# The ring of transposed expert weights moves to another buffer and is first filled ahead of the gate matrix

## The chip, the core and the metric

The kernel runs on one core of a Trainium2 chip. The metric is the device time of one launch in microseconds (us); lower is better. The core has five engines with an instruction queue each: PE (TensorE, matrix products), DVE (VectorE), ACT (ScalarE), POOL (GpSimd) and SP (SyncE, which here only issues transfers). Each works through its queue in order and waits on semaphores. Transfers between memory and the on-chip buffers are issued from the queues of SP, ACT and POOL.

## What is computed

One layer of a streaming encoder on 1152 rows (9 tiles of 128): two attention-like branches, a merge, and then a PEER layer, which is where the change lies. Each row scores 128 x 128 single-neuron experts in 8 heads and takes the best 16 of each head:

```python
def peer(x, w_pq, sub_keys, expert_u, expert_v):
    ...
        q = (xi @ w_pq).reshape(P_BLOCK, P_HEADS, 2, P_HALF)
        s = jnp.einsum('thpd,hpkd->thpk', q, sub_keys).astype(jnp.float32)
        sv, si = lax.top_k(s, P_TOPK)
        ...
        fv, fi = lax.top_k(cand, P_TOPK)
        eidx = jnp.take_along_axis(cidx, fi, axis=-1)
        g = jax.nn.softmax(fv, axis=-1)
        act = jax.nn.gelu(jnp.einsum('thkd,td->thk', expert_u[eidx], xi).astype(jnp.float32), approximate=False)
        return jnp.einsum('thk,thkd->td', (g * act).astype(xi.dtype), expert_v[eidx])
```

All arrays are float32; `expert_u` and `expert_v` are 16384 x 1024 each, 64 MB each.

## The kernel before

The early phases (modulation, projections, attention on the first tiles) end about 950 us into the launch. From there `phase_experts` runs everything else at once, in two streams that share the engines.

**The gathered rows.** Six of the nine tiles are done by gathering expert rows. A unit is one tile and one head, 48 in all. For each unit POOL gathers 16 rows of `expert_u` and 16 of `expert_v` for every one of the 128 partitions (L2570): one gather is 128 x 1024 floats, 512 KB, and goes into `expert_rows`, a ring of 12 places. DVE takes 16 dot products of the u rows (`dots`, L2801), ACT takes the gelu (L2647), DVE multiplies it with the softmax gate (`weights`, L2871) and accumulates the 16 v rows (`acc`, L2819). A place of the ring comes free when DVE has used it. DVE also chooses the experts of a unit two units ahead (`choose`), and the last unit of a tile closes the tile's sum.

**The side work.** Beside the rows run, dealt out piece by piece ("beats") between the row instructions, the projections, attention and merge of the other tiles, and at last the three dense tiles 3, 4 and 5. These three don't gather. Their 24 (tile, head) picks are turned to one-hot form, and PE builds a gate matrix (the `gates` beats: DVE writes one-hot tiles at L2232 and L2235, PE multiplies at L2259, ACT copies out at L2184 into `stage`, which lies over all of `branchT`, and stores it to `gate_rows` in memory at L2188, 12 stores in all). Then 128 dense steps (`expert` beats) follow, one for each of 128 groups of experts: PE forms the hidden values from `uT` (`hidden`, L2270), ACT takes gelu (L2214), DVE multiplies with the gate (`vector_step`, L2244), PE mixes with `vj` (`mixed`, L2279), two steps behind the hidden ones.

**Buffers of the dense steps.** `uT` and `vj` are rings of four steps, 512 KB a step, both laid into `branchT`, side by side; `stage` lies over both. The gate comes back from `gate_rows` into `keep`, four steps in one load of 768 KB. `W`, the gelu's output, lies at the front of the buffer `side` (columns 0 to 1535). `side` has 6672 columns and holds the weight rings of the earlier beats.

**The order.** `side_beats` deals the beats to the half units. Each beat has a cost of PE time and a cost of DVE time; the beats fill a half until its budget of 25.5 us of PE (plus the DVE costs) is spent. SP, ACT and DVE each write their instructions in that order: the two lists of unit n stand on ACT before and after the gelu of unit n+1, and on DVE among the dots of unit n+1 and the accumulations of unit n. ACT fills the rings: when its last copy of the gate matrix is done, `scalar_gates` waits for the stores and then issues u, v of steps 0 to 3 and the gate's first two loads; afterwards each step's gelu issues the next loads.

Of the kernel before, what the change touches and what calls it, by code (L numbers as in the profile page):

```python
# [13 lines left out]
D = 1024  # L14
KD = D // P
# [23 lines left out]
class Steps:  # L39


    def __init__(self, eng, sem, base=0):
        self.eng, self.sem, self.base, self.n = eng, sem, base, 0
# [2098 lines left out]
class Dense:  # L2142
# [5 lines left out]
    def __init__(self, nc, io, m, side, ps, keep, tok, hT, branchT, ident, gate_rows):  # L2148
        self.io, self.ps, self.ident, self.gate_rows, self.tok = io, ps, ident, gate_rows, tok
        self.h2T = hT[:, :, DENSE[0] * P:(DENSE[-1] + 1) * P]  # L2150
        flat = branchT[:, :, :].rearrange("p b t -> p (b t)")
        self.uT = flat[:, 0:4 * D].rearrange("p (s k i) -> p s k i", s=4, k=KD)
        self.vj = flat[:, 4 * D:8 * D].rearrange("p (s d) -> p s d", s=4)
        self.stage = flat[:, 0:8 * D].rearrange("p (s j t) -> p s j t", s=2, j=PK)
        self.W = side[:, 0:4 * TC].rearrange("p (s t) -> p s t", s=4)
        G = 2 * 12 * JG * 32
        over = keep[:, 0:G]
        self.gate = over.rearrange("p (s u j t) -> p s u j t", s=2, u=12, j=JG)
        self.one = [keep[:, at:at + 1024].rearrange("p (c t i) -> p c t i", c=2, t=4) for at in (0, 1024, 2048, G + 9 * P)]
        self.dT = keep[:, G:G + 9 * P].rearrange("p (d c t) -> p d c t", d=3, c=3)  # L2160
        self.iota = m.sb("iota128", [P, 2, PK])
        self.iota_loaded = m.sem("iota128_loaded")
        self.tok_ready, self.tok_turned, self.dT_ready = m.sem("tok_ready"), m.sem("tok_turned"), m.sem("dT_ready")
        self.one_ready, self.one_scaled = m.sem("one_ready"), m.sem("one_scaled")
        self.g_psum, self.g_taken = m.sem("g_psum"), m.sem("g_taken")
        self.stage_stored = m.sems("stage_stored", 2)
        self.uT_loaded, self.vj_loaded = m.sems("uT_loaded", 4), m.sems("vj_loaded", 4)
        self.gate_loaded = m.sems("gate_loaded", 2)
        self.h_psum, self.act_ready, self.w_ready = m.sem("h_psum"), m.sem("act_ready"), m.sem("w_ready")
        self.y_psum = m.sem("y_psum")  # L2170

    def scalar_turned(self, act):
        for d in range(3):
            act.wait_ge(self.tok_turned, d + 1)
            act.activation(self.dT[:, d].rearrange("p c t -> p (c t)"), self.ps[:, 4 + d, 0:3 * P], ACT.Copy).then_inc(self.dT_ready, 1)  # L2175

    def scalar_gates(self, act, pair):
# [13 lines left out]
            return  # L2191
        for s in range(2):
            act.wait_ge(self.stage_stored[s], self.GROUPS // 16 * 16)
        for e in range(4):
            self.load_u(act, e)
            self.load_v(act, e)
        for g in range(2):
            self.load_gate(act, g)

    def load_u(self, act, e):  # L2200
        act.dma_start(self.uT[:, e % 4], self.io["expert_uT"][e]).then_inc(self.uT_loaded[e % 4], 16)
# [92 lines left out]
def side_beats():  # L2294
# [3 lines left out]
    beats = [("block", n, 9.0, 0.5, 1) for n in range(Project.BLOCKS)] + [("row", n, 7.5, 0.6, 1) for n in range(Project.ROWS)]  # L2298
# [23 lines left out]
            beats[start:] = mixed  # L2322
    early = len(beats)
    beats += [("turned", 0, 3, 0, 0)] + [("gates", b, 5.0, 4.3, 2) for b in range(Dense.GROUPS // 2)]
    beats += [("expert", e, 11.2, 0.6, 1) for e in range(PK)]
    halves = [[] for _ in range(2 * UNITS + 1)]
    n, spent, end = 0, 0.0, HALF
# [722 lines left out]
```

## Time and profile before

| what | us |
|---|---|
| median of 3 runs | 4363.56 (4359.86 to 4365.23) |
| the profiled execution | 4371.27 |
| its span in the trace | 4369.4 |
| DVE busy in the span | 3099.9 (71%) |
| PE busy | 3400.2 (78%) |
| POOL busy | 1825.7 (42%) |
| moved by the transfers | 1224.53 MB, 280 GB/s on average |

The averages run over stages with different limits. The page cuts the span into 40 slices of about 109 us; the gate matrix is built in slices 24 and 25 and the dense steps run in slices 26 to 39 (counted from 1). Within such a stage three things are read: how busy each engine is, how busy the transfers are, and which wait ends last. The transfers' share is the mean over 16 engines and can read slightly above 1 where records overlap.

### The profile page before, as it was taken

The page shows a single profiled execution, that of the slowest core. Times are in us where ns is not written, and L with a number is a line of the kernel's source. Part 1 is how long each engine was busy: PE and PEld are TensorE (multiplying, and loading weights), DVE is VectorE, ACT ScalarE, POOL GpSimd, SP SyncE. Part 2 cuts the span into 40 slices and gives each one's busy share as a digit, 9 for nine tenths or more (in the row PEclk, how much of TensorE's full clock was granted, in tenths as well). Part 3 has the DMA queues.
Part 4 walks back from the last instruction along what each step waited for, and adds up shares of the span by engine and source line. Part 5 has one row for each costly group of instructions (what it writes and reads, how often), then busy time and mean ns, then how long its engine had stood idle before and what let it go on. Part 6 is the DMA issues. An engine that isn't in the chain of part 4 may idle for free.

```text
span 4369.4 us, 36478 instructions
## 1 busy us (share of the span) xinstructions
PE 3400.2 (78%) x11284; PEld 1990.7 (46%) x11284; DVE 3099.9 (71%) x6059; ACT 790.8 (18%) x1362; POOL 1825.7 (42%) x1558
## 2 busy tenths in 40 slices
PE   5766849878878397783898666898998989889880
PEld 2434445545446254452454455444444444444440
DVE  1143130156788888886689899788888888888896
ACT  1141020124113211232121244110000001101000
POOL 0000000045555566621223322566666666666674
PEclk8877979989999698895899777999999999999995
DMA  6201113288898899955777765999999999999996
GB/s 276 73 23 63 39 60 108 99 326 301 318 315 286 279 383 364 364 180 170 231 238 256 238 181 179 377 409 409 408 403 398 409 405 399 410 393 409 409 399 225
DMA packets 456964, 1224.53 MB, mean 280 GB/s; under 512 B 41189, under 2 KB 185973, under 8 KB 454717
## 3 DMA queue, kind: packets, MB, share of 16 engines
q0 software_dynamic: 221184, 805.40, 49.0%
q1 hardware_dynamic: 129040, 205.62, 13.5%
q10 hardware_dynamic: 106560, 211.35, 12.9%
q8 instruction: 84, 1.38, 0.1%
q14 instruction: 96, 0.78, 0.0%
HBM read 1159.89 MB, written 62.33 MB: 280 GB/s over the span
## 4 chain that ended last, share of the span: by engine, by line
DVE 26%; PE 22%; DMA 20%; issue 9%; POOL 4%; ACT 3%; SPq 1%; ACTq 0%; DVEq 0%; POOLq 0%
DMA expert_rows<-in_expert_u,expert_index 10%; PE ps_all L1960 10%; DVE expert_rows L2801 9%; POOL expert_rows L2570 4%; DMA expert_rows<-in_expert_v,expert_index 3%; DVE acc L2819 3%; PE ps_all L1159 2%; DVE keep L2232 2%; PE ps_all L1983 2%; DMA hT<-in_w_blk 2%; PE ps_all L1147 1%; PE ps_all L1409 1%; DMA x_rows<-side 1%; PE ps_all L1372 1%; DMA score_rows<-side 1%
## 5 line engine op out<-in xcount | busy, mean ns | idle before, releaser
L2570 POOL DMA_INDIRECT expert_rows<-in_expert_u,expert_index x768 | 891.4, 1161 | 1093.0 <-DVE acc L2819 407.4
L2570 POOL DMA_INDIRECT expert_rows<-in_expert_v,expert_index x768 | 922.8, 1202 | 816.1 <-DVE dots L2801 471.8
L2819 DVE SCALAR_TENSOR_TENSOR acc<-expert_rows,weights,acc 128x1024 f32<-128x1024 f32 x756 | 943.4, 1287 | 128.1 <-DMA expert_rows<-in_expert_v,expert_index 125.2
L2801 DVE CUSTOM_DVE_ANT_0 expert_rows<-expert_rows,h_rows_sb 128x1024 f32<-128x1024 f32 x768 | 916.5, 1221 | 75.3 <-DMA expert_rows<-in_expert_u,expert_index 66.8
L2279 PE MATMUL ps_all<-branchT,side 128*128 128x512 f32 x1536 | 732.3, 629 | 136.4 <-DVE side L2244 134.3
L2270 PE MATMUL ps_all<-hT,branchT 128*128 128x384 f32 x2048 | 682.6, 487 | 13.7 <-DMA branchT<-in_expert_uT 13.7
L1960 PE MATMUL ps_all<-hT,side 128*128 128x384 f32 x1600 | 551.5, 502 | 57.2 <-ACT hT L2041 18.5
L2279 PEld LDWEIGHTS ps_all<-branchT,side 128*128 128x128 f32 x1536 | 304.6, 202 | 525.3 <-issue 340.4
L2270 PEld LDWEIGHTS ps_all<-hT,branchT 128*128 128x128 f32 x2048 | 389.8, 190 | 312.3 <-issue 74.8
L1960 PEld LDWEIGHTS ps_all<-hT,side 128*128 128x128 f32 x1600 | 311.5, 196 | 279.1 <-ACT hT L2041 19.1
L2259 PE MATMUL ps_all<-keep 128*128 128x128 f32 x768 | 147.1, 361 | 82.8 <-DVE keep L2232 53.3
L2214 ACT ACTIVATE side<-ps_all 128x384 f32<-128x384 f32 x128 | 60.3, 490 | 758.5 <-PE ps_all L2270 758.0
L1147 PE MATMUL ps_all<-hT 128*128 128x320 f32 x512 | 154.3, 464 | 51.8 <-DMA hT<-in_w_blk 45.2
L2259 PEld LDWEIGHTS ps_all<-keep 128*128 128x128 f32 x768 | 132.2, 260 | 97.9 <-DVE keep L2232 91.5
L2647 ACT ACTIVATE gelu<-dots 128x16 f32<-128x16 f32 x48 | 10.3, 216 | 795.9 <-DVE dots L2801 791.1
L1147 PEld LDWEIGHTS ps_all<-hT 128*128 128x128 f32 x512 | 104.1, 205 | 100.7 <-DMA hT<-in_w_blk 48.8
L572 POOL COPY sel_pair<-keep 128x256 f32 x4 | 1.6, 400 | 345.9 <-POOLq L68 276.3
L1983 PE MATMUL ps_all<-branchT,side 128*128 128x384 f32 x384 | 131.7, 486 | 0.0
L2184 ACT ACTIVATE branchT<-ps_all 128x512 f32<-128x512 f32 x96 | 102.0, 1064 | 123.7 <-PE ps_all L2259 123.0
L2232 DVE TENSOR_TENSOR keep<-keep,iota 128x1024 f32<-128x1024 f32 x96 | 117.0, 1219 | 9.7 <-ACT keep L2175 9.7
L2093 DVE TENSOR_TENSOR side<-ps_all,side 128x384 f32<-128x384 f32 x48 | 26.6, 554 | 135.4 <-PE ps_all L1983 133.1
L1983 PEld LDWEIGHTS ps_all<-branchT,side 128*128 128x128 f32 x384 | 73.0, 190 | 50.9
(384 smaller groups left out, 3831.9 us busy)
## 6 DMA issues: line engine op xcount, KB each, us to landing
branchT<-in_expert_uT ACTq DMA_DIRECT2D x128, 512.0 KB, 7.2
branchT<-in_expert_vj ACTq DMA_DIRECT2D x128, 512.0 KB, 9.7
side<-in_w_blk SPq DMA_DIRECT2D x60, 512.0 KB, 5.5
w_mod_ring<-in_w_mod SPq DMA_DIRECT2D x12, 2048.0 KB, 17.3
gate_rows<-branchT ACTq DMA_DIRECT2D x12, 2048.0 KB, 10.4
keep<-gate_rows ACTq DMA_DIRECT2D x32, 768.0 KB, 12.6
side<-in_w_oT SPq DMA_DIRECT2D x24, 512.0 KB, 4.3
side<-in_w_pqT SPq DMA_DIRECT2D x24, 512.0 KB, 5.9
```

Of the source, the lines that this page charges most:

```text
L1147: mm = pe.matmul(ps[:, 2 * (n % 2) + c, 0:self.HALF], self.w[n % 3][:, k, :], hT[:, k, TC + c * self.HALF:TC + (c + 1) * self.HALF], start ...
L1159: mm = pe.matmul(ps[:, 6 + n % 2, :], hT[:, k, TC + t * P:TC + (t + 1) * P], self.wr[r % 2][:, k, :], start=(k == 0), stop=(k == KD - 1))
L1960: mm = pe.matmul(ps[:, n % 4, 0:TC], self.w[:, n % WEIGHTS, k, :], src(k), start=(k == 0), stop=(k == KD - 1))
L1983: mm = pe.matmul(ps[:, 4 + m % 4, 0:TC], self.wp[:, m % 4, k, :], branchT[:, 4 * (m % 2) + k, self.cols], start=(k == 0), stop=(k == 3))
L2184: act.activation(self.stage[:, u % 2, :, 4 * at:4 * at + 4].rearrange("p j t -> p t j"), self.ps[:, b % 4, :].rearrange("p (t j) -> p t j" ...
L2232: dve.tensor_tensor(own, self.dT[:, d, 0:2, t:t + 4].unsqueeze(3).to_broadcast([P, 2, 4, PK]), self.iota[:, :, :].unsqueeze(2).to_broadcas ...
L2259: mm = pe.matmul(ps[:, b % 4, n * PK:(n + 1) * PK], self.one[b % 4][:, 0, n, :], self.one[b % 4][:, 1, n, :], start=True, stop=True)
L2270: mm = pe.matmul(ps[:, e % 2, 0:TC], self.uT[:, e % 4, k, :], self.h2T[:, k, :], start=(k == 0), stop=(k == KD - 1))
L2279: mm = pe.matmul(ps[:, 2 + 2 * d + c, :], self.W[:, e % 4, d * P:(d + 1) * P], self.vj[:, e % 4, c * 512:(c + 1) * 512], start=(e == 0), s ...
L2570: pool.indirect_dma_start(rows[:, r % ROWS, :], None, io[table], bass.IndirectOffsetOnAxis(ap=eidx[:, q % 3, k:k + 1], axis=0)).then_inc(r ...
L2801: dve.tensor_tensor_reduce(rows[:, r % ROWS, :], rows[:, r % ROWS, :], h2[:, :], 1.0, 0.0, ALU.mult, ALU.add, dot[:, j, k:k + 1]).then_inc ...
L2819: dve.scalar_tensor_tensor(own, rows[:, r % ROWS, :], wgt[:, j, k:k + 1], own, ALU.mult, ALU.add).then_inc(row_used, 1)
```

## The change

Three things. The ring `uT` moves from the front of `branchT` to columns 2048 to 6143 of `side`, where neither `stage` nor `W` lies. Its first four loads are issued at the front of `scalar_turned`, before the gate matrix is built; behind the last store of the gate matrix now only the first gate load, the four v loads and the second gate load are issued, in this order. And `side_beats` gets a beat without instructions, `reloaded`, of 16 us of PE time between the last `gates` beat and the first `expert` beat, which moves every dense step to a later place in the row work.

```diff
-        self.uT = flat[:, 0:4 * D].rearrange("p (s k i) -> p s k i", s=4, k=KD)
+        self.uT = side[:, 2 * D:6 * D].rearrange("p (s k i) -> p s k i", s=4, k=KD)
...
     def scalar_turned(self, act):
+        for e in range(4):
+            self.load_u(act, e)
         for d in range(3):
...
             act.wait_ge(self.stage_stored[s], self.GROUPS // 16 * 16)
+        self.load_gate(act, 0)
         for e in range(4):
-            self.load_u(act, e)
             self.load_v(act, e)
-        for g in range(2):
-            self.load_gate(act, g)
+        self.load_gate(act, 1)
...
     beats += [("turned", 0, 3, 0, 0)] + [("gates", b, 5.0, 4.3, 2) for b in range(Dense.GROUPS // 2)]
+    beats.append(("reloaded", 0, 16, 0, 0))
     beats += [("expert", e, 11.2, 0.6, 1) for e in range(PK)]
```

ACT, where the picks have been turned and the gate matrix begins (`keep<-ps_all` are the turned picks, `branchT<-ps_all` the first copies of the gate matrix, `gates,gates_sum<-best` the softmax of a gathered unit). Before:

```order
L2647 ACTIVATE gelu<-dots 128x16
L2586 ACT_TABLE_LOAD
L2586 ACTIVATE gates,gates_sum<-best,neg_best 128x16
L2175 ACTIVATE keep<-ps_all 128x384 x3
L2184 ACTIVATE branchT<-ps_all 128x4x128 x8
```

After (its lines are counted in the changed file):

```order
L2649 ACTIVATE gelu<-dots 128x16
L2588 ACT_TABLE_LOAD
L2588 ACTIVATE gates,gates_sum<-best,neg_best 128x16
L2202 DMA side<-in_expert_uT 128x1024 x4
L2177 ACTIVATE keep<-ps_all 128x384 x3
L2186 ACTIVATE branchT<-ps_all 128x4x128 x8
```

The four u loads now stand ahead of the three copies of the turned picks.

ACT, behind the last store of the gate matrix (`gelu<-dots` is the gelu of a gathered unit, `side<-ps_all` that of a dense step). Before, from the last of four u and v pairs on:

```order
L2201 DMA branchT<-in_expert_uT 128x1024
L2204 DMA branchT<-in_expert_vj 128x1024
L2207 DMA keep<-gate_rows 128x1536 x2
L2214 ACT_TABLE_LOAD
L2214 ACTIVATE side<-ps_all 128x384
L2201 DMA branchT<-in_expert_uT 128x1024
L2647 ACTIVATE gelu<-dots 128x16
L2586 ACT_TABLE_LOAD
```

After:

```order
L2190 DMA gate_rows<-branchT 128x32x128
L2208 DMA keep<-gate_rows 128x1536
L2205 DMA branchT<-in_expert_vj 128x1024 x4
L2208 DMA keep<-gate_rows 128x1536
L2649 ACT_TABLE_LOAD
L2649 ACTIVATE gelu<-dots 128x16
L2588 ACT_TABLE_LOAD
L2588 ACTIVATE gates,gates_sum<-best,neg_best 128x16
L2215 ACT_TABLE_LOAD
L2215 ACTIVATE side<-ps_all 128x384
```

The gathered unit's gelu stood behind the first dense step's gelu and stands ahead of it now; four loads are gone from the front, and the gate comes first.

DVE at the same place (`keep<-keep,iota` is the last one-hot tile, `side<-side,keep` a dense step). Before:

```order
L2232 TENSOR_TENSOR keep<-keep,iota 128x1024
L2235 TENSOR_TENSOR keep<-keep 128x512
L2244 TENSOR_TENSOR side<-side,keep 128x384
L2723 RECIPROCAL gates_inv<-gates_sum 128x1
L2725 TENSOR_SCALAR gates<-gates,gates_inv 128x16
L2871 TENSOR_TENSOR weights<-gelu,gates 128x16
L2819 SCALAR_TENSOR_TENSOR acc<-expert_rows,weights,acc 128x1024 x6
```

After:

```order
L2233 TENSOR_TENSOR keep<-keep,iota 128x1024
L2236 TENSOR_TENSOR keep<-keep 128x512
L2725 RECIPROCAL gates_inv<-gates_sum 128x1
L2727 TENSOR_SCALAR gates<-gates,gates_inv 128x16
L2873 TENSOR_TENSOR weights<-gelu,gates 128x16
L2821 SCALAR_TENSOR_TENSOR acc<-expert_rows,weights,acc 128x1024 x8
L2245 TENSOR_TENSOR side<-side,keep 128x384
```

The first dense step moved behind the `weights` of the unit and eight of its accumulations. At the far end, one dense step (the last) moved from ahead of the last 16 dots to behind them; 32 accumulations follow them in both.

## Rows read from the trace of the kernel before

**Rows 1.** The page's 40 slices: transfers' busy share in tenths, and their rate.
```profile
DMA  6201113288898899955777765999999999999996
GB/s 276 73 23 63 39 60 108 99 326 301 318 315 286 279 383 364 364 180 170 231 238 256 238 181 179 377 409 409 408 403 398 409 405 399 410 393 409 409 399 225
```
**Rows 2.** Stretches: us, busy (count) of PE, PEld, DVE, ACT, POOL; PEclk, DMA share, GB/s.
```profile
2510.00:2727.00 217.00, 141.99 (x744) 127.56 (x744) 213.19 (x265) 98.49 (x93) 49.11 (x30) 0.76 0.61 181
2727.60:2738.00 10.40, 0.57 (x6) 0.38 (x4) 0.00 (x0) 1.02 (x1) 0.00 (x0) 0.67 0.72 209
2741.00:2755.00 14.00, 13.15 (x37) 7.73 (x38) 0.85 (x3) 5.35 (x8) 0.00 (x0) 0.86 1.02 411
2755.00:2761.00 6.00, 6.00 (x18) 3.23 (x17) 5.86 (x7) 0.49 (x1) 3.51 (x3) 1.00 0.54 170
2761.00:3255.00 494.00, 458.32 (x1205) 231.39 (x1204) 435.82 (x785) 45.43 (x82) 318.75 (x282) 0.98 1.03 408
```
**Rows 3.** DVE's waits from 2728 us to the end: us in total, times, longest.
```profile
DVE acc L2819 <- DMA expert_rows<-in_expert_v,expert_index: 123.8, 122, 2.2
DVE expert_rows L2801 <- DMA expert_rows<-in_expert_u,expert_index: 48.9, 58, 1.7
DVE side L2244 <- DMA keep<-gate_rows: 27.2, 1, 27.2
```
**Rows 4.** DVE in order of time at the last one-hot tile: start, us, engine, line.
```profile
2726.25 0.69 DVE L2235 TENSOR_TENSOR keep<-keep 128x512 f32<-128x512 f32 x1
2754.11 0.56 DVE L2244 TENSOR_TENSOR side<-side,keep 128x384 f32<-128x384 f32 x1 [27.17 <-DMA keep<-gate_rows]
...
2755.33 4.87 DVE L2819 SCALAR_TENSOR_TENSOR acc<-expert_rows,weights,acc 128x1024 f32<-128x1024 f32 x4
```
**Rows 5.** ACT in order of time over the same stretch (ACTq: its queue issues).
```profile
2729.26 0.37 ACTq L2188 DMA_DIRECT2D gate_rows<-branchT  x1
2738.27 0.35 ACTq L2201 DMA_DIRECT2D branchT<-in_expert_uT  x1
...
2742.16 1.03 ACTq L2207 DMA_DIRECT2D keep<-gate_rows  x2
2743.23 1.28 ACT L2214 ACT_TABLE_LOAD   x1 [13.99 <-issue]
2748.75 0.49 ACT L2214 ACTIVATE side<-ps_all 128x384 f32<-128x384 f32 x1 [4.24 <-PE ps_all L2270]
...
2749.14 0.21 ACT L2647 ACTIVATE gelu<-dots 128x16 f32<-128x16 f32 x1
```
**Rows 6.** POOL's first gather behind the stall.
```profile
2756.89 1.74 POOL L2570 DMA_INDIRECT expert_rows<-in_expert_v,expert_index  x1 [31.72 <-DVE acc L2819]
```
**Rows 7.** ACT, where the gate matrix begins.
```profile
2502.30 1.23 ACT L2175 ACTIVATE keep<-ps_all 128x384 f32<-128x384 f32 x3
```
**Rows 8.** DVE at the same place.
```profile
2502.88 1.23 DVE L2232 TENSOR_TENSOR keep<-keep,iota 128x1024 f32<-128x1024 f32 x1 [9.69 <-ACT keep L2175]
```
**Rows 9.** Stretches, columns as in rows 2: where the transfers' rate falls, and the end.
```profile
3255.00:3325.00 70.00, 58.47 (x148) 28.94 (x147) 62.43 (x109) 9.09 (x16) 45.75 (x41) 0.95 0.99 382
...
3595.00:3615.00 20.00, 18.20 (x45) 8.87 (x44) 19.58 (x35) 4.05 (x7) 12.92 (x11) 0.92 0.90 328
...
3880.00:3900.00 20.00, 17.05 (x44) 8.38 (x43) 19.58 (x37) 4.05 (x7) 13.18 (x12) 0.96 0.90 322
3900.00:4230.00 330.00, 303.81 (x795) 153.03 (x793) 290.63 (x523) 28.73 (x52) 215.83 (x186) 0.97 1.03 409
4230.00:4240.00 10.00, 7.11 (x12) 2.79 (x12) 9.79 (x15) 4.05 (x7) 7.53 (x8) 0.83 0.91 317
```
**Rows 10.** POOL's groups from 4253 to 4321 us: count, busy us, mean ns, idle before.
```profile
L2570 POOL DMA_INDIRECT expert_rows<-in_expert_v,expert_index x32 | 45.1, 1410 | 9.8 <-issue 9.8
L2570 POOL DMA_INDIRECT expert_rows<-in_expert_u,expert_index x7 | 12.2, 1736 | 2.1 <-issue 2.1
```
**Rows 11.** DVE at the end of the 15th unit behind the gate matrix.
```profile
3608.00 0.17 DVE L2871 TENSOR_TENSOR weights<-gelu,gates 128x16 f32<-128x16 f32 x1
```

## The prediction

> **What bounds the kernel now.** Read first the 40 slices [rows 1]: from slice 27 (2839 us) to slice 39 the transfers are busy to nine tenths or more and move about 400 GB/s; in slices 24 and 25, where the gate matrix is built, they are busy to five or six tenths. The stretches say the same more finely [rows 2]: 181 GB/s with DVE busy 213 of 217 us while the gate matrix is built, so that stage is DVE's; then 408 GB/s without a gap for the 494 us from 2761 on, and 409 GB/s still from 3900 to 4230 us [rows 9]. DVE's waits in the dense stage are almost all for gathered rows, 123.8 and 48.9 us in 180 short waits [rows 3]. So the dense stage is bound by bytes, and only what the transfers no longer carry, or the time in which they stand idle, comes off its end.
>
> Between the two stages lies one wait of another kind: 27.2 us of DVE, once, for the gate's first load [rows 3]. Read it in order of time. DVE ends its last one-hot product at 2726.9 and starts the first dense step at 2754.11 [rows 4]. ACT issues the last store of the gate matrix at 2729.26, waits for it until 2738.27, issues ten loads, and the gate's stand last [rows 5]. The ring of 12 rows is full meanwhile, so POOL gathers nothing for 31.7 us [rows 6].
>
> The reader is to see that DVE's 27 us and the transfers' loss are two sizes. From 2741 to 2755 the transfers run at 411 GB/s, loading the rings, though DVE stands [rows 2]. They stand only at both ends: while the store is alone (2727.6 to 2738, share 0.72) and from 2755 to 2761, share 0.54, until POOL's first gathers reach them.
>
> **The change part by part.** *DVE's own path.* After the change the first dense step no longer stands ahead of the row work, but the row work stands behind `weights`, which needs a gelu that ACT reaches only behind the same wait for the store. So the 16 us dealt in do not go into the stall; they sit behind it. ACT resumes at 2738.27 as before; six issues at 0.49 us (eight took from 2738.27 to 2742.16 [rows 5]) take it to 2741.2, the table load of 1.28 to 2742.5, the gelu of 0.21 to 2742.7 and `weights` to about 2743.0. Before, the accumulations began at 2755.33 [rows 4]. DVE gains 12.3 us there. The first dense step follows eight accumulations later (1.22 us each, 4.87 for four [rows 4]), at 2752.8. It needs the gate, now first in line: the loads issued first landed in 3.6 us (PE starts on u of step 0 at 2741.85, 3.58 us behind its issue at 2738.27), the gate's behind all others in 11.9 (2742.16 to 2754.1). That puts it at 2741.9 to 2750.2: in time at both ends. Its cover is these eight accumulations; without them the dense step would wait up to 7 us. The u loads of steps 0 and 1 are no longer waited for at all: PE's first two hidden products go into the store's wait, where PE stands.
>
> *The transfers.* Four u loads of 0.524 MB, 2.1 MB, leave the bound stretch: at 409 GB/s that is 5.1 us. They go to 2502 us, ahead of a stage that moves 181 GB/s, and cost it nothing in bytes. The hole from 2755 to 2761 closes, since the first gather goes out 1.6 us behind the first accumulation's start (2756.89 against 2755.33 [rows 4, 6]), so at 2744.6, while loads still run (3.7 MB from 2739 on, to 2748 at 409 GB/s). It is 6 x (1 - 0.54) = 2.8 us by the share, 6 x (1 - 170/409) = 3.5 by the rate; I take 3.0. At the far end one dense step more stands behind the start of the last unit that has any, so one v load, 0.524 MB or 1.3 us, falls into the end, where the transfers have room. Sum: 5.1 + 3.0 + 1.3 = 9.4 us.
>
> The Trainium skill's page "DMA: Bandwidth & Descriptors", section "Bandwidth", says that transfers from HBM into SBUF are bound by HBM's share of about 358 GB/s. The trace disagrees with 409 GB/s over 494 us [rows 2], and the measurement decides; by the page's figure the moved u loads would be worth 5.9 us, and the sum 0.8 us more.
>
> *The price.* The four issues stand on ACT ahead of the copies of the turned picks, at 2502.30 [rows 7], and DVE waits for just these [rows 8], with PE's transposes done and the whole gate stage, DVE's, queued behind. Four issues at 0.35 to 0.49 us [rows 5] cost 1.4 to 1.9 us, part of which may lie beside the activation ahead of them: I take 1.5, all of it on the path. SP and POOL are not passed. The new beat has no instruction and costs nothing by itself.
>
> *The end.* From 4253 us on POOL sets the pace: it issues 39 gathers in 67.5 us without waiting for DVE (idle only "issue", 2.1 and 9.8 us; 1736 and 1410 ns each [rows 10]). The last 48 rows stand in the same order after the change, except for the one dense step of 0.55 us that now falls between them, where DVE waits for rows anyhow. So the end shifts as a whole. The last dense step, 16 dots later than before, still has 32 gathers of 54.9 us behind it [rows 10], many times what PE needs to mix it.
>
> Sum: 9.4 - 1.5 = 7.9 us. The profiled execution is 4371.27 us, 1.9 outside its span of 4369.4; after, 4363.4. It is 7.7 above the median of the runs, 4363.56, from which the same 7.9 us come off: **4355.7 us**.
>
> **The rivals.** *DVE's lead is kept.* If the row work, not the bytes, decides up to the end, DVE's 12.3 - 1.5 = 10.8 us come through, and with the last hole (4230 to 4240, 10 x (1 - 317/409) = 2.2 us [rows 9]) up to 13: 4350.6 to 4352.8. For it speaks that DVE is busy 9.79 of 10 us from 4230 on [rows 9], so it was not bound by bytes there; against it, 172.7 us of waits for rows in the stage [rows 3].
>
> *The holes move.* The rate falls at four places [rows 9]: 70 x (1 - 382/409) = 4.6 us from 3255 to 3325, 4.0 from 3595 to 3615, 4.3 from 3880 to 3900, and the 2.2 just named; 15.1 together. They lie at the end of units with four dense steps instead of five (the order has five such, units 5, 10, 15, 20 and 26 behind the gate matrix; unit 15 ends at 3608.00 [rows 11], inside its hole; only unit 5 shows none): the ring is full of v rows, DVE is choosing, and no weights are asked for. The deal shifts them to units 2, 7, 12, 18 and 23. If each leaves 4.6, that is 23 instead of 15.1, and the gain is gone: 4363.6. The same mechanism helps if the early ones leave none, as unit 5 did.
>
> *Slower.* It is one mechanism carried further: the short unit 2 comes while the rows are still ahead of the transfers, and if this makes every short unit stop the gathers for more than (15.1 + 7.9 + 8.7) / 5 = 6.3 us, the kernel is slower by over 0.2%, at 4372 or more. No hole of that size is in the trace; the largest is 4.6.
>
> *It does nothing of what it says.* The row work dealt in does stand behind the store's wait, as said; were the loads moved too without effect (the bytes hidden anyway), the 1.5 us of issues would be left: 4365. This goes with the second rival.
>
> **How the numbers follow.** 0.2% of this kernel, 8.7 us, is about what a measurement can tell from no change, so the line of faster is at 4354.8, just beside the forecast. The sum of bytes, 4352.8 to 4359.6 with 4355.7 in it: 0.60, of which 0.25 lies below the line. DVE's lead kept, 4350.6 to 4352.8 or a little under: 0.17. The holes take it back, 4359.6 to 4372: 0.17. Slower: 0.06. So faster 0.25 + 0.17 = 0.42, within 0.2% 0.35 + 0.17 = 0.52, slower 0.06. The range leaves out the lower edge of the first rival and the upper part of the second: 4349.5 to 4361.5.
>
> **What would show it.** The wait of 27.2 us on the gate becomes one of about 16 us ahead of `weights`, for ACT's gelu; accumulations begin 12.3 us earlier against the last one-hot product. The stretch behind it has no hole like 2755 to 2761. DVE's first one-hot product comes 1.5 us later behind the turned picks. DVE's waits for rows grow by some 3 us or more, which is the part of its lead that the bytes take back. The last 16 dots start about 8 us earlier in the span. The forecast is wrong if that lead is there at 2830 us and gone at 4250 (holes), if DVE's waits for rows don't grow (its lead decides), or if the gate lands later than 2752.8.

## The result and the profile after

| | median | runs | against before |
|---|---|---|---|
| before | 4363.56 us | 4353.36 to 4372.47 (7) | |
| after | 4343.34 us | 4335.61 to 4346.88 (7) | 0.9952, 95% interval 0.9940 to 0.9963 |

The change gains about 20 us, 0.5%, which is 12 us more than forecast and 6 below the range. The profiled execution took 4340.38 us (span 4338.5). It lies 30.9 below the one before, profile against profile; 6.3 of that is there already at unit 18, ahead of anything the change touches. That place lay between 2476 and 2493 us in the seventeen profiles of this study, so spans are compared by stretches below.

The page's slices after [rows 1] have 411 to 412 where 409 stood:
```profile
DMA  6201113288898899955767766999999999999997
GB/s 278 73 23 64 40 44 125 95 314 305 324 319 278 278 376 380 370 166 186 231 230 266 254 179 179 344 411 412 398 412 411 398 412 411 400 412 404 405 408 275
```
Stretches after, columns as in rows 2:
```profile
2741.00:2755.00 14.00, 0.83 (x2) 0.56 (x3) 0.94 (x2) 5.34 (x8) 0.00 (x0) 0.50 0.85 320
2755.00:2761.00 6.00, 6.00 (x13) 3.28 (x12) 6.00 (x6) 0.00 (x0) 4.00 (x4) 0.60 1.01 399
2761.00:3255.00 494.00, 457.77 (x1204) 231.15 (x1203) 440.87 (x796) 48.84 (x88) 324.16 (x283) 0.98 1.02 406
3255.00:3325.00 70.00, 64.61 (x175) 32.48 (x173) 59.52 (x99) 6.51 (x12) 45.99 (x41) 1.00 1.03 412
```
The hole from 2755 to 2761 [rows 2] is closed, but a new one stands ahead of it (320 GB/s where 411 was). The one from 3255 to 3325 [rows 9] is gone from its place. DVE at the last one-hot product [rows 4], and the `weights` of units 18, 20 and 46 (of 48, counted from 0), at which the span is cut below:
```profile
2482.36 0.18 DVE L2873 TENSOR_TENSOR weights<-gelu,gates 128x16 f32<-128x16 f32 x1
...
2722.39 0.69 DVE L2236 TENSOR_TENSOR keep<-keep 128x512 f32<-128x512 f32 x1
...
2723.53 0.18 DVE L2873 TENSOR_TENSOR weights<-gelu,gates 128x16 f32<-128x16 f32 x1
2723.74 9.82 DVE L2821 SCALAR_TENSOR_TENSOR acc<-expert_rows,weights,acc 128x1024 f32<-128x1024 f32 x8
2754.06 0.56 DVE L2245 TENSOR_TENSOR side<-side,keep 128x384 f32<-128x384 f32 x1 [20.50 <-ACT side L2215]
...
2794.07 0.18 DVE L2873 TENSOR_TENSOR weights<-gelu,gates 128x16 f32<-128x16 f32 x1
...
4255.22 0.18 DVE L2873 TENSOR_TENSOR weights<-gelu,gates 128x16 f32<-128x16 f32 x1
```
Unit 19's `weights`, at 2723.53, wait for nobody: accumulations start 0.7 us behind the last one-hot product, and the wait comes behind them, 20.5 us, on ACT. ACT's own rows [rows 5] say why it is so long:
```profile
2726.36 0.37 ACTq L2190 DMA_DIRECT2D gate_rows<-branchT  x1
2745.98 0.34 ACTq L2208 DMA_DIRECT2D keep<-gate_rows  x1
...
2749.00 1.28 ACT L2649 ACT_TABLE_LOAD   x1 [22.66 <-issue]
2750.29 0.21 ACT L2649 ACTIVATE gelu<-dots 128x16 f32<-128x16 f32 x1
...
2753.53 0.87 ACT L2215 ACTIVATE side<-ps_all 128x384 f32<-128x384 f32 x2
```
The last store now takes 19.6 us to be waited for (9.0 before). In the five profiles with the deal ahead of the first dense step it lands 19.0 to 19.5 us behind its issue, in the twelve others after 8.7. The accumulations free rows, and POOL [rows 6] sends gathers beside the store; this row is the first of eight, the last at 2734.79, and the next comes at 2756.08:
```profile
2725.30 1.74 POOL L2572 DMA_INDIRECT expert_rows<-in_expert_v,expert_index  x1 [5.85 <-DVE acc L2821]
...
2756.08 1.74 POOL L2572 DMA_INDIRECT expert_rows<-in_expert_u,expert_index  x1 [20.36 <-DVE acc L2821]
```
Where the gate matrix begins, ACT [rows 7] issues the u loads beside a table load and goes on with its copies right behind it:
```profile
2496.53 0.34 ACTq L2202 DMA_DIRECT2D side<-in_expert_uT  x1
2496.76 1.28 ACT L2588 ACT_TABLE_LOAD   x1
2496.91 1.42 ACTq L2202 DMA_DIRECT2D side<-in_expert_uT  x3
2498.05 0.31 ACT L2588 ACTIVATE gates<-best,neg_best 128x16 f32<-128x16 f32 x1
...
2498.37 1.25 ACT L2177 ACTIVATE keep<-ps_all 128x384 f32<-128x384 f32 x3
```
DVE's waits from 2728 us on [rows 3] fell, for v rows by 15.7 us and for u rows by 4.6:
```profile
DVE acc L2821 <- DMA expert_rows<-in_expert_v,expert_index: 108.1, 107, 2.2
DVE expert_rows L2803 <- DMA expert_rows<-in_expert_u,expert_index: 44.3, 55, 1.7
DVE side L2245 <- ACT side L2215: 20.5, 1, 20.5
```
And the end runs at another pace. POOL's groups from 4225 us on [rows 10], 1032 ns for each of the last 32 gathers in place of 1410:
```profile
L2572 POOL DMA_INDIRECT expert_rows<-in_expert_v,expert_index x32 | 33.0, 1032 | 9.8 <-issue 9.8
```
Below, the ring's place is its new address, the early fill its first four loads ahead of the gate matrix, the gate first the gate's first load ahead of the ring loads, and the deal the new beat `reloaded`. To place the gain, the span is cut at the three `weights`. Before, they start at 2488.68, 2804.98 and 4272.68, after at 2482.36, 2794.07 and 4255.22. So the **transition** (18 to 20) takes 311.7 in place of 316.3 us, the **stage** (20 to 46) 1461.2 in place of 1467.7, the **end** (46 to the span's end) 83.3 in place of 96.7. Three terms, each tested below. All profiles by these stretches, the ratio from the timed runs:

| kernel | ring starts at byte | transition | stage | end | ratio (95%) |
|---|---|---|---|---|---|
| before | 56704 | 316.3 | 1467.7 | 96.7 | |
| before, again | 56704 | 316.7 | 1467.8 | 91.3 | |
| after | 209152 | 311.7 | 1461.2 | 83.3 | 0.9952 |
| after, again | 209152 | 308.6 | 1461.1 | 83.5 | 0.9962 (0.9950-0.9974) |
| after without the deal | 209152 | 305.8 | 1462.2 | 88.4 | 0.9959 (0.9946-0.9972) |
| before + deal | 56704 | 315.7 | 1468.5 | 83.8 | 0.9991 (0.9979-1.0002) |
| after, ring filled late | 209152 | 313.2 | 1460.9 | 83.4 | 0.9974 (0.9962-0.9986) |
| before, ring's place alone | 209152 | 316.9 | 1460.2 | 85.5 | 0.9976 (0.9959-0.9993) |
| before, gate first alone | 56704 | 316.4 | 1467.7 | 91.0 | 0.9993 (0.9979-1.0008) |
| after, deal later | 209152 | 305.8 | 1460.5 | 83.4 | 0.9954 (0.9941-0.9968) |
| before, both rings 128 B on | 56832 | 316.5 | 1454.1 | 88.3 | 0.9964 (0.9948-0.9979) |
| before, side buffer 128 B off | 209024 | 318.0 | 1467.7 | 84.9 | 0.9999 (0.9987-1.0012) |
| deal later, all aligned | 209408 | 305.5 | 1433.8 | 83.3 | 0.9874 (0.9852-0.9896) |
| before + lead of four rows | 56704 | 318.1 | 1470.4 | 83.7 | 0.9985 (0.9970-1.0000) |
| the same, again | 56704 | 318.0 | 1470.7 | 83.8 | |
| after, ring 128 B off | 209024 | 308.4 | 1468.2 | 83.8 | 0.9969 (0.9957-0.9982) |
| early fill and gate first alone, 128 B off | 209024 | 307.1 | 1469.4 | 91.0 | 0.9970 (0.9959-0.9982) |

The bytes are addresses within a partition, from the built programs' allocation.

### The profile page after: what moved, and what is told of

Read it like the earlier page. It is cut to its first block, busy times and chain, and to the rows that moved or that the text cites. A ratio compares the mean times of both kernels' runs of the same rounds, so it can differ in the third digit from the quotient of the medians.

```text
span 4338.5 us, 36478 instructions
## 1 busy us (share of the span) xinstructions
PE 3403.1 (78%) x11284; PEld 1996.5 (46%) x11284; DVE 3099.6 (71%) x6059; ACT 790.4 (18%) x1362; POOL 1806.7 (42%) x1558
## 3 DMA queue, kind: packets, MB, share of 16 engines
q1 hardware_dynamic: 129040, 205.62, 13.6%
## 4 chain that ended last, share of the span: by engine, by line
DVE 26%; PE 21%; DMA 20%; issue 10%; POOL 5%; ACT 2%; SPq 1%; ACTq 0%; DVEq 0%; POOLq 0%
DMA expert_rows<-in_expert_u,expert_index 11%; PE ps_all L1960 11%; DVE expert_rows L2803 9%; POOL expert_rows L2572 5%; DVE acc L2821 3%; PE ps_all L1983 2%; DVE keep L2233 2%; DMA expert_rows<-in_expert_v,expert_index 2%; DMA hT<-in_w_blk 2%; PE ps_all L1409 1%; PE ps_all L1147 1%; DMA x_rows<-side 1%; DMA score_rows<-side 1%; PE ps_all L1372 1%; PE ps_all L1375 1%
## 5 line engine op out<-in xcount | busy, mean ns | idle before, releaser
L2572 POOL DMA_INDIRECT expert_rows<-in_expert_v,expert_index x768 | 910.6, 1186 | 789.5 <-DVE dots L2803 472.9
L2271 PE MATMUL ps_all<-hT,side 128*128 128x384 f32 x2048 | 684.2, 488 | 18.3 <-ACT side L2215 17.2
L1960 PE MATMUL ps_all<-hT,side 128*128 128x384 f32 x1600 | 550.2, 501 | 57.2 <-ACT hT L2041 18.5
L2271 PEld LDWEIGHTS ps_all<-hT,side 128*128 128x128 f32 x2048 | 390.4, 191 | 318.0 <-issue 80.2
L1960 PEld LDWEIGHTS ps_all<-hT,side 128*128 128x128 f32 x1600 | 311.0, 196 | 278.2 <-ACT hT L2041 19.1
```

The source lines that it names most:

```text
L1960: mm = pe.matmul(ps[:, n % 4, 0:TC], self.w[:, n % WEIGHTS, k, :], src(k), start=(k == 0), stop=(k == KD - 1))
L2271: mm = pe.matmul(ps[:, e % 2, 0:TC], self.uT[:, e % 4, k, :], self.h2T[:, k, :], start=(k == 0), stop=(k == KD - 1))
L2572: pool.indirect_dma_start(rows[:, r % ROWS, :], None, io[table], bass.IndirectOffsetOnAxis(ap=eidx[:, q % 3, k:k + 1], axis=0)).then_inc(r ...
```

## The experiments

**Taking the parts apart.** The theory at this point: bytes give the stage's part, the last dense step's place gives the end's. First, after without its new beat:
```diff
-    beats.append(("reloaded", 0, 16, 0, 0))
```


> The change without the new beat: the ring lies in the side buffer, its four loads go out at about 2497 us, the gate's first load goes out first behind the store, but no row work is dealt ahead of the first dense step. Theory (bytes in the stage, and the place of the last dense step in the end): the 2.1 MB are gone from the stage, 5 to 8 us, and the end, whose order is that of the kernel before, is as long as before (97 us from the last unit's weights): 0.996 x before less noise, 5 to 8 us faster than before, so 0.998 to 0.9988. Rival (the end gets short because the ring is further ahead, whatever the order): the end takes 83 us here too, 18 to 21 us faster, 0.995 to 0.996. Rival (the deal is all): same as before, 1.000.

4342.38 us, as fast as with the deal: the theory's 5 to 8 us are missed. The time is the one that the first rival named, but not for its reason, as the end took 88.4 us and not 83; and the deal is not all. ACT shows the transition as it is without the deal:
```profile
2725.44 0.37 ACTq L2190 DMA_DIRECT2D gate_rows<-branchT  x1
2734.17 0.34 ACTq L2208 DMA_DIRECT2D keep<-gate_rows  x1
...
2737.18 1.28 ACT L2215 ACT_TABLE_LOAD   x1 [11.78 <-issue]
2737.24 0.41 ACTq L2202 DMA_DIRECT2D side<-in_expert_uT  x1
2738.48 0.49 ACT L2215 ACTIVATE side<-ps_all 128x384 f32<-128x384 f32 x1
```
The store is over in 8.7 us, the hidden product is there already, and the gelu needs only the table. DVE's wait is 16.7 us in place of 27.2, and the 10.5 between them are the transition's gain (316.3 to 305.8). So the early fill with the gate first is worth 10.5 us there, and with the deal 3 to 6 of them are gone again (308.6 and 311.7), behind the slower store.

The deal alone, on the kernel before:
```diff
+    beats.append(("reloaded", 0, 16, 0, 0))
```


> The kernel before with the new beat alone: row work of 16 us is dealt ahead of the first dense step, the ring of transposed weights stays where it was and is filled behind the store. Theory: DVE goes on with accumulations at the last one-hot product without a wait for ACT, POOL's gathers run beside the store; the 2.1 MB stay in the stage, so the stage gains 3 to 5 us (the hole behind the gate's load), and the end, in which the last dense step now stands behind the last 16 dots, takes 83 us in place of 97: 13 to 18 us faster in all, 0.996 to 0.997. Rival (the early fill is what counts, the deal does nothing): 0.999 to 1.001, with the end at 97 us.

4355.63 us. The medians are 6.5 us apart, but the ratio's interval, 0.9979 to 1.0002, just reaches no change. The end is 83.8 as expected; the stage's 3 to 5 us are not there (1468.5), nor is much in the transition. By the profile the deal is worth its end and nothing else.

The changed kernel with the ring filled late:
```diff
 def scalar_turned(self, act):
-        for e in range(4):
-            self.load_u(act, e)
...
         for e in range(4):
+            self.load_u(act, e)
             self.load_v(act, e)
```


> The changed kernel, but the first four loads of transposed weights go out behind the store again (gate first, then the pairs, then the gate's second load). Against the changed kernel only the early fill is taken back. Theory (bytes): 2.1 MB more in the stage at 412 GB/s, 5.1 us slower than the changed kernel, 15 us faster than before (0.9965); PE's first two hidden products move from 2726 us behind the store. Rival (the early fill is hidden anyway, since DVE waits for the gate and not for bytes): as the changed kernel, 0.995. Rival (the order of loads is all): as before, 1.000.

4348.24 us, 5.6 more than the changed kernel beside it: the size of the theory, at another place. The stage is as short as in the changed kernel (1460.9); what grew is the transition, where the four loads stand. From unit 20 to unit 46 every kernel here moves nearly the same bytes, 592.0 to 595.5 MB (592.0 before, 594.3 here). A stage with as many bytes that runs 7 us shorter cannot be explained by bytes.

> The changed kernel unchanged, to see from one execution to the next what repeats. Theory: the end takes 83 us from the last unit's weights again, with gathers 1.24 us apart, and the stage moves 411 to 413 GB/s; 0.995 of before. Rival (the end's pace is chance): an end of 90 us or more in this profile.

4342.67 us; transition 308.6, stage 1461.1, end 83.5. The stage and the end repeat within 0.2 us.

**What shortens the stage.** All three kernels so far with 1461 to 1462 us (four profiles) have the ring in the side buffer *and* the gate's load first. One part each:
```diff
-        self.uT = flat[:, 0:4 * D].rearrange("p (s k i) -> p s k i", s=4, k=KD)
+        self.uT = side[:, 2 * D:6 * D].rearrange("p (s k i) -> p s k i", s=4, k=KD)
```


> The kernel before with the ring's place alone changed: the transposed weights land in the side buffer instead of the first half of the merged-heads buffer; order and moment of every load are as before. In the profiles the kernels with the gate first and the ring in the side buffer (the changed kernel, without its deal, with the late fill) need 1460.9 to 1462.2 us from the weights of unit 20 to those of unit 46, the two others 1467.7 and 1468.5. Theory P (the place where the ring lies gives this): 1461 to 1462 us here, 6 us faster than before in all, 0.9985. Theory Q (the place is indifferent; the gate's load ahead of the rings gives it): 1467 to 1469 us, 1.000.

```diff
+        self.load_gate(act, 0)
         for e in range(4):
             self.load_u(act, e)
             self.load_v(act, e)
-        for g in range(2):
-            self.load_gate(act, g)
+        self.load_gate(act, 1)
```


> The kernel before with the gate's first load issued ahead of the eight ring loads and nothing else. Theory Q: the gate lands some 8 us earlier, DVE's first dense step comes at about 2745 in place of 2754.1, the gathers restart earlier while the ring loads still run, and the time from unit 20's weights to unit 46's is 1461 to 1462: 8 to 12 us faster, 0.997 to 0.998. Theory P (the ring's place gives the 6 us): the first dense step comes earlier all the same, 3 us of hole are saved, and unit 20 to 46 takes 1467 to 1469: 0.9993. The end, in the order of before: 88 to 97 us.

The place alone gives it: 1460.2 us, 4355.01 in all. The gate first alone gives nothing in the stage (1467.7), and nothing in the transition either, against both theories. Its wait is as long as before's, only for another engine:
```profile
DVE side L2244 <- ACT side L2214: 26.7, 1, 26.7
```
The u load now lands behind the gate, PE's hidden product waits for it, and ACT's gelu for that. PE there:
```profile
2747.15 18.32 PE L2270 MATMUL ps_all<-hT,branchT 128*128 128x384 f32 x48 [15.99 <-DMA branchT<-in_expert_uT]
```
So the gate first gains only with the early fill; the early fill without the gate first was not run.

Is it the buffer or the address? The old ring starts at byte 56704, 128 behind a multiple of 256; the new one at 209152, a multiple of 256. Both rings 128 bytes on inside the old buffer, which puts both on multiples of 512; and the ring in the side buffer, 128 bytes off:
```diff
-        self.uT = flat[:, 0:4 * D].rearrange("p (s k i) -> p s k i", s=4, k=KD)
-        self.vj = flat[:, 4 * D:8 * D].rearrange("p (s d) -> p s d", s=4)
+        self.uT = flat[:, 32:4 * D + 32].rearrange("p (s k i) -> p s k i", s=4, k=KD)
+        self.vj = flat[:, 4 * D + 32:8 * D + 32].rearrange("p (s d) -> p s d", s=4)
```


> The kernel before with both rings moved on by 32 numbers (128 bytes) inside the merged-heads buffer, nothing else: that buffer starts at byte 56704 of a partition, 128 behind a multiple of 256, so both rings then start on a multiple of 512. From unit 20's weights to unit 46's the kernels with the ring in the side buffer (byte 209152, a multiple of 256) took 1460.2 to 1462.2 us, those with it at byte 56704 1467.7 to 1468.5. Theory A (the alignment of a load's target in SBUF sets what its bytes cost): 1461 us or, with the second ring aligned as well, down to 1455: 6 to 13 us faster, 0.997 to 0.9985. Theory B (the buffer counts, not the address within it): 1467 to 1469, 1.000.

```diff
-        self.uT = flat[:, 0:4 * D].rearrange("p (s k i) -> p s k i", s=4, k=KD)
+        self.uT = side[:, 2 * D - 32:6 * D - 32].rearrange("p (s k i) -> p s k i", s=4, k=KD)
```


> The kernel before with the ring of transposed weights alone in the side buffer, but 128 bytes ahead of the place that the changed kernel uses: at byte 209024, 128 behind a multiple of 256, as the old place was. Theory A (alignment): unit 20 to 46 takes 1467 to 1469 us as before, 1.000. Theory B (the buffer): 1460 to 1462, as with the ring in its new place, 0.9976 to 0.9985.

The address it is: 1454.1 us in the old buffer with both rings aligned (13.6 less, 4347.61 us in all), and 1467.7 in the side buffer off the boundary (4361.8, no gain). The plateau of the slices moves with it. Both rings aligned:
```profile
GB/s 277 73 23 60 43 47 122 95 310 306 314 323 284 279 376 379 366 168 188 227 235 266 252 160 189 350 414 413 410 410 394 414 414 406 413 393 413 414 404 254
```
The side buffer, 128 bytes off:
```profile
GB/s 277 73 23 59 44 48 121 94 314 313 316 318 290 284 383 366 364 170 178 228 241 260 237 176 184 363 409 409 408 401 402 407 409 395 409 392 409 409 401 268
```
The plateau is 414 GB/s in the one and 409 in the other, for the same loads. The Trainium skill's page "DMA: Bandwidth & Descriptors", section "How a descriptor splits into AXI transactions", says that a descriptor that does not start on a multiple of 256 bytes has its first transaction start at the boundary below, and that the bytes ahead of its start cost beats all the same. The rule is on what a transaction reads, and here the address is the target; in the direction the trace agrees, with 409 GB/s off the boundary and 412 to 414 on it. By that section of the Trainium skill a row of 4096 bytes begun 128 late would cost 132 beats for 128, an estimate of 3.1%. The u loads are 62 of the 579 MB that move between 2800 and 4230 us, some 156 us of the stage, and their 7 us are 4.5%.

**The rest off the boundary.** The 12 gathered rows, 433 of the stage's 592 MB, started at byte 115616, 160 behind a multiple of 256. This kernel is the next run's, with the rows and both rings on multiples of 512:
```diff
+        m.sb("rows_pad", [P, 24])
         rows = m.sb("expert_rows", [P, ROWS, D])
...
-        self.uT = side[:, 2 * D:6 * D].rearrange("p (s k i) -> p s k i", s=4, k=KD)
-        self.vj = flat[:, 4 * D:8 * D].rearrange("p (s d) -> p s d", s=4)
+        self.uT = side[:, 2 * D + 40:6 * D + 40].rearrange("p (s k i) -> p s k i", s=4, k=KD)
+        self.vj = flat[:, 4 * D + 32:8 * D + 32].rearrange("p (s d) -> p s d", s=4)
```


> The changed kernel with the beat behind the fourth dense step, and with both rings and the 12 gathered rows starting on multiples of 512 bytes (the rows, 71% of the stage's bytes, started 32 bytes behind a multiple of 128 until now). Theory A (alignment sets what bytes cost): if 128 bytes more of alignment took 1.3% from the ring's queue, the rows, which were further off, give as much or more: unit 20 to 46 in 1440 us or less in place of 1460, 4320 us, 0.990. If only the ring's first 256 count: 1455, 4336. Theory B (the buffer counts): 1460 to 1462, 4341, 0.9954.

**4309.46 us, 0.9874: it beats both kernels.** The stage is 1433.8 us, 26.7 less than with the one ring aligned (the next run) and 6 below what was expected. Its slices:
```profile
GB/s 280 74 24 54 48 36 121 110 257 311 335 323 295 275 361 387 358 209 186 209 222 272 256 195 180 312 419 418 416 412 419 405 419 419 406 419 413 413 419 274
```
The plateau is 419 GB/s where 409 stood [rows 1]. Both rings alone gave 13.6 us, so some 20 are left for the rows: for 433 MB, half as much per MB as the u ring's 6.6 us for 62. The pad also moves the smaller buffers behind the rows by 96 bytes; that the rows give the 20 us is likely by their bytes, but they were not moved alone, and multiples of 256 and of 512 were not told apart.

**The transition and the end together.** The deal behind the fourth dense step, so that no gathers run beside the store but the last dense step still moves:
```diff
-    beats.append(("reloaded", 0, 16, 0, 0))
     beats += [("expert", e, 11.2, 0.6, 1) for e in range(PK)]
+    beats.insert(len(beats) - PK + 4, ("reloaded", 0, 16, 0, 0))
```


> The changed kernel with its beat of 16 put behind the fourth dense step instead of ahead of the first: the first dense step stands ahead of the row work again, and the last one still falls behind the last 16 dots. Theory: the transition is that of the kernel without the deal (first dense step at about 2739, 10 us gained from unit 18's weights to unit 20's, since no gathers slow the last store), and the end is that of the changed kernel (83 to 84 us from unit 46's weights, POOL's last 32 gathers 1000 to 1030 ns each): 5 us better than either, 4337 us, 0.994. Rival (the end depends on how far the ring is ahead, not on the last dense step's place): end at 88 us, 4342, 0.9955. Rival (what the earlier start gives is taken back by holes in the stage): 0.9955 too, with unit 20 to 46 at 1467.

Transition 305.8 and end 83.4, each as the theory has it; from unit 18 on the profile is 3 to 6 us shorter than the two of the changed kernel. The median, 4341.73, is only 1 to 2 us lower than theirs, which these runs cannot tell from nothing.

**What shortens the end.** First the kernel before once more:

> The kernel before once more, for its profile: does the end take 97 us from unit 46's weights again, with the last 32 gathers at 1400 ns (theory: yes, 94 to 98), or is it 84 to 90 (rival: the end's pace changes from one execution to the next)? And does unit 20 to 46 take 1467 to 1469 again (theory: yes)?

4361.2 us, with an end of 91.3 and the last 32 gathers at 1203 ns: neither theory's number. Ends in the old order took 84.9 to 96.7 us in eight profiles (mean 89.6), those with the deal's order 83.3 to 83.8 in seven (mean 83.5). So the end before is not a constant but a spread, and in the deal's order the spread is not seen. What happens is seen beside the last 16 dots. Before, DVE does them with no pause, 1.15 us apart, and each gather of POOL lasts nearly as long as two of them. DVE:
```profile
4256.11 1.21 DVE L2801 CUSTOM_DVE_ANT_0 expert_rows<-expert_rows,h_rows_sb 128x1024 f32<-128x1024 f32 x1
...
4257.26 1.21 DVE L2801 CUSTOM_DVE_ANT_0 expert_rows<-expert_rows,h_rows_sb 128x1024 f32<-128x1024 f32 x1
```
POOL beside it:
```profile
4257.29 1.99 POOL L2570 DMA_INDIRECT expert_rows<-in_expert_u,expert_index  x1 [0.30 <-issue]
4259.59 1.99 POOL L2570 DMA_INDIRECT expert_rows<-in_expert_u,expert_index  x1 [0.31 <-issue]
```
So DVE uses the rows up faster than POOL asks for new ones: at unit 46's `weights` only three more rows had been asked for, and DVE then waits for 20 of the 32 rows left, 12.2 us. To test it, the order of before, but DVE stays behind by four rows, in the last unit's dots (shown) and in the last two units' sums (the same lines, with `q >= UNITS - 2`):
```diff
                     dve.wait_ge(row_loaded[r % ROWS], r // ROWS * 16 + 16)
+                    f = min(r + LEAD, 2 * K * UNITS - 1)
+                    if q == UNITS - 1:
+                        dve.wait_ge(row_loaded[f % ROWS], f // ROWS * 16 + 16)
```


> The kernel before, but in the last 48 rows (the last unit's dots, the last two units' accumulations) DVE also waits until the row four places ahead has landed, so that it starts late and then works without a pause between. Theory (a DVE that waits for each row slows POOL's issue of the next, and a DVE that lags keeps POOL fast): the last 32 gathers take 1000 to 1050 ns each in place of 1190 to 1410, and the end takes 84 to 86 us from unit 46's weights in place of 85.5 to 96.7 (mean of five such ends 90.6): 5 us faster, 0.9988. Rival (POOL's pace is set by the transfers or by itself): gathers at 1200 to 1400 ns, and the end 3 to 5 us longer for the wait, 1.001.

> The kernel before with DVE waiting for the row four places ahead in the last 48 rows, once more for its profile. Ends in the old order took 84.9 to 96.7 us from unit 46's weights in seven profiles, with the last 32 gathers at 1073 to 1410 ns; with the lead 83.7 and 1018 in one. Theory (the lead keeps POOL's pace): 83 to 85 us and under 1050 ns again. Rival (that one was a lucky end of the old kind): 85 to 97.

Ends of 83.7 and 83.8 us, the last 32 gathers at 1019 and 1020 ns in the two, 11 rows ahead at unit 46's `weights`; the time 4355.94 us, 0.9985, an interval that just reaches no change. The same dots, now 1.28 us apart since each waits a little for its row, leave POOL at half the time. DVE in the first of the two:
```profile
4255.64 1.23 DVE L2805 CUSTOM_DVE_ANT_0 expert_rows<-expert_rows,h_rows_sb 128x1024 f32<-128x1024 f32 x1
...
4256.91 1.23 DVE L2805 CUSTOM_DVE_ANT_0 expert_rows<-expert_rows,h_rows_sb 128x1024 f32<-128x1024 f32 x1
```
POOL beside them:
```profile
4255.42 0.97 POOL L2571 DMA_INDIRECT expert_rows<-in_expert_u,expert_index  x1 [0.30 <-issue]
4256.70 0.97 POOL L2571 DMA_INDIRECT expert_rows<-in_expert_v,expert_index  x1 [0.30 <-issue]
```
A DVE that is 0.13 us slower per row makes POOL 1.0 us faster per row. The Trainium skill's page "SBUF — State Buffer", section "SBUF: two separate sides", has a port pair that DVE and GpSimd share as an exclusive lock, the loser blocked for the other's whole instruction; a DVE instruction with two inputs in SBUF takes it only against a GpSimd one that reads SBUF. Gathers of 1.99 us against 0.97 beside the same dots would fit such a lock. Gathers of 0.94 us beside the eight accumulations from 2723.74 on in the changed kernel, 1.2 us apart and with two inputs as well, speak against it. So what slows POOL is not shown; that it hangs on DVE's pace is. Behind the dots it is the same: in the order of before DVE waits for row after row and the gathers take 1410 ns on average, with the lead 1019. In the old order the end falls with the rows ahead at unit 46 (three rows 96.7, four 91.0 to 91.3, five 85.5 to 88.4, six 84.9). In the deal's order five are enough for 83.3 and 83.8; why, these runs don't settle.

**Do the three terms add?** The changed kernel with the ring 128 bytes off the boundary, and the early fill and gate first alone at that address (the same edit, and the new beat out):
```diff
-        self.uT = side[:, 2 * D:6 * D].rearrange("p (s k i) -> p s k i", s=4, k=KD)
+        self.uT = side[:, 2 * D - 32:6 * D - 32].rearrange("p (s k i) -> p s k i", s=4, k=KD)
```


> The changed kernel with the ring 128 bytes further down in the side buffer (byte 209024, 128 behind a multiple of 256, as in the kernel before), so that the early fill, the gate first and the deal stay and the ring's new alignment goes. Theory (the three parts add): unit 20 to 46 takes 1467 to 1469 us, the end 83 to 84, and the kernel is 7 us slower than the changed one: 4350 us, 0.997 to 0.998. Rival (the address matters only where the ring is filled late): as the changed kernel, 0.9955.

> The changed kernel without its deal and with the ring 128 bytes further down, so that the early fill and the gate first alone are left. Theory: 10 us gained from unit 18's weights to unit 20's (305 to 307 us in place of 316.5), 1467 to 1469 from unit 20 to 46, and an end in the old order, 85 to 97 us: 10 us faster than before, 0.9975 to 0.998. Rival (the bytes moved early are given back in the stage): unit 20 to 46 takes 1472 or more, 0.9990.

4349.52 us, 6 to 7 above the changed kernel, with the stage back at 1468.2 and the other two stretches unmoved. And 4348.22 us with a transition of 307.1 (9.4 less than before), a stage of 1469.4 and an end of 91.0. The stretches lie within 0.4 us of what was expected, the ratios just below their ranges; of the 9.4 us at most 1.7 are given back in the stage.

The sum, from means: transition 316.5 (the two profiles of before) to 309.6 (three of the changed order), 6.9 us; stage 1467.7 to 1461.1 (two and two), 6.6; end 89.6 (eight of the old order) to 83.5 (seven of the new), 6.1. Together 19.6, against 20.2 in the medians of the runs.

## Why the prediction was wrong

Two terms that the sum put at nothing make up the 12 us that it lacks: the address of the moved ring (6.6 us) and the end (6.1). The part that it did forecast, 7.9 us, came out at 6.9 in the transition, but two of the steps that lead to it failed (DVE's own path, and the store that its gathers slow), so this near agreement is partly luck.

*What bounds the stage.* "Bound by bytes" was right and not enough. Bytes also have a price by their target's address, and the moved ring got a better one: 6.6 us that no term named, because the diff line that moves `uT` was read as a change of place that costs nothing.

*DVE's own path: failed.* "the row work stands behind `weights`, which needs a gelu that ACT reaches only behind the same wait for the store". It does not: the gelu of that unit, 19, came before the gate matrix (2500.5 us before the change, 2496.53 after it), and the one behind the store is unit 20's. Accumulations began at 2723.74, not 12.3 us earlier than before but 31.6 (6.3 of it there at unit 18). What followed was also missed: the gathers they set free slowed the store from 9 to 19.6 us, so that the first dense step came at 2754.06, no earlier than before in the span.

*The transfers: size roughly right, the way to it not shown.* 9.4 us were forecast from bytes and holes. The early fill with the gate first is worth 9.4 to 11.0 us in the four profiles without the deal beside the store, and it is seen as a shorter wait of DVE in the transition (27.2 to 16.7). In the changed kernel 6.9 are left there. Transition and stage together, at the ring's old alignment, it is worth 7.7 us with the deal as without (1776.6 and 1776.5 us against 1784.0 and 1784.5 before). Whether the bytes moved away or DVE's shorter wait brings these, the runs do not tell apart, as both come to about that size.

*The price: failed, small.* 1.5 us for four issues ahead of the turned picks; they lie beside a table load, and the copies start right behind its activation. From unit 18's `weights` to the first one-hot tile [rows 8] the seven profiles with the early fill take 14.7 us on average (14.0 to 16.6; the changed kernel's own is the longest), the ten others 14.4 (13.1 to 15.2): 0.3 us, less than the spread.

*The end: failed.* "So the end shifts as a whole." POOL's 1410 ns per gather were taken as POOL's own pace; with a DVE that stays four rows behind, the same gathers take 1019. The one dense step named as harmless, and the order around it, are worth 6.1 us on average; the way from that order to the rows ahead stays open.

*The rivals.* Holes that move: the deal moved the one at 3255, but at the old alignment the stage is 1468.2 to 1468.5 with it and 1467.7 to 1469.4 without (the lead left aside), so they don't grow. The slower case did not come up. DVE's lead kept: its sign came, as DVE's waits for rows fell by 20.3 us where the prediction wanted them to grow by 3. But the sign doesn't tell: 11.9 of the 20.3 are the last 32 rows, 12.2 us before and 0.3 after, which is the end's term; and of the 9.4 us by which the transition shortens at the old alignment without the deal, 1.7 are gone in the stage.

## What to carry to other kernels

A buffer that is moved gets a new address, and in a stage bound by transfers the address is a term of the sum: work out where each large target starts, and align it (here that shortens the stage by 34 us, more than the change gains). Where POOL issues gathers beside a busy DVE, read its nanoseconds per gather as the pair's pace, not POOL's, and try a DVE that trails by a few rows (here it shortened the end to 83.7 us; the whole, 0.9985, can hardly be told from no change). And before a wait is moved to another place, look at which unit's result it needs, and at what the work set free will send beside the transfer that all are waiting for.

## What the runs showed of the hardware that was not expected

- Loads into SBUF whose targets start 128 or 160 bytes behind a multiple of 256 are slower than aligned ones: 409 GB/s in the plateau before, 412 with one ring aligned, 414 with two, 419 with the rows too; the stage goes from 1467.7 to 1433.8 us.
- A gather's issue on POOL takes 1.99 us beside dots that follow each other at 1.15 us, 0.97 beside the same dots at 1.28 us.
- Eight gathers beside a 2 MB store stretched the wait for it from about 9 to 19.6 us.
